# An encoder layer with 16384 experts on eight cores: the weight casts in rows of 2 KB, one store moved in its queue, a third one-hot buffer

## Chip, cores and metric

The kernel runs on one Trainium2 chip, on 8 cores, one batch element (2048 tokens of width 1024) on each core. The metric is the device time in microseconds of the slowest core. No core talks to another; each reads and casts its own copy of the expert tables.

## What is computed

One layer, with float32 inputs (cut to what matters here; `mla` and `dilated` stand for the two attentions):

```
n = rms_norm(x, g_mix);  z = n @ w_in
h = x + concat(rms_norm(mla(z)), rms_norm(dilated(z))) @ w_out
# PEER: 8 heads, each picks 16 of 128*128 experts
xn = rms_norm(h, g_ffn);  q = (xn @ w_peer_q) in 8 heads x 2 halves of 64
v1, i1 = top_k(q_half1 @ keys1.T, 16);  v2, i2 = top_k(q_half2 @ keys2.T, 16)
cand = v1[:, None] + v2[None, :];  top, pos = top_k(cand, 16);  g = softmax(top)
a = gelu(xn . peer_u[expert]);  h += sum(g * a * peer_v[expert])
h += sigmoid(rms_norm(h) @ w_gate) * (p @ w_proj);  out = rms_norm(h)
```

The kernel evaluates the experts densely: for each block of 512 tokens, 128 slices of 128 experts are multiplied with `peer_u`, put through gelu, multiplied with a gate matrix that is zero where an expert was not picked, and multiplied with `peer_v`.

## The kernel before

**Stages.** (1) Projections and both keys and values, for 4 blocks of 512 tokens. (2) Dilated attention, 80 units `DU`. (3) Latent attention: 256 steps `("u", n)`, of which 64 belong to one block of 512 queries. When a block is through, its tail (`("t", b, ...)`: norms, output projection in eight pieces `wo`, the norm before the experts) is woven into the steps of the next block. (4) Experts: 4 blocks of 128 ticks. A tick `("h", n)` is one 128-expert slice of `peer_u` (line 910, eight matmuls of 512 columns), `("y", m)` is half a pair of slices of `peer_v` (line 925, eight matmuls), 17 ticks behind; `("g", k)` multiplies two slices with the gates.

**Order.** `order()` writes out one list, ORDER; PE, ACT, DVE and the SP queue all walk through it, each doing its part of every item. So each engine keeps the order of the list, and an engine that waits holds up everything behind. `cost()` gives the planner's costs by which side work is spread over ticks.

**Routing.** `route_steps()` gives the routing of one block of tokens: eight query pieces `pq` (weights through the ring `wring` of four), scores `sc`, top-k steps `l1`, `l2`, the lookup `lk`, and for each group of 128 tokens 16 one-hot steps `("oh", i, k)` on DVE (two tensor-tensor instructions, `onehot`) with 16 gate steps `("gm", i, k)` on PE (eight matmuls of 128 columns, line 897) that multiply the one-hots into gates; ACT copies the gates and stores them to `g_d`. Before, `gm k-1` stands behind `oh k`, and there are two one-hot buffers `OH`; `oh k` waits for `gm k-2`. Routing of block 0 stands among the attention steps from step 103 on and in the first ticks; routing of block b+1 (b = 0, 1, 2) stands among the ticks of block b.

**Casts.** The expert tables come as float32, 64 slabs each of 256 x 1024. GpSimd issues 128 DMAs (`cast`, line 596) from DRAM to DRAM that write them as bf16 to `u16_d` and `v16_d`. CASTS orders them in groups of 16: eight slabs of u, eight of v, enough for 16 ticks. Cast c waits until cast c-2 has landed, so two are in flight. The first 8 are paced by the projections, 20 by the dilated attention, 64 by the latent attention, and 36 by every third `y` of block 0. Three larger casts of other weights to `w16_d`, and the loads of `masks`, `wuq`, `wpp` and `pT`, stand in the same queue. `load_u(n)` for the first 128 slices and `load_v(k)` for the first 64 wait in the SP queue for their cast.

**The SP queue.** It issues all loads in the order of ORDER. `piece(n+4)` is issued at the item that uses piece n, and waits until PE has used piece n. At `("s", b)` it waits for the block's last norm and stores the residual (`h2_d`, 2 MB) and the normed tokens (`xn_d`, 1 MB); it loads `Ym` of the next block at step 120 after that store has landed, and the next block's tail writes `oT` only when the `xn_d` store has landed. For block 0, `("s", 0)` stands at the end of its tail, step 101, ahead of its query pieces (steps 103 to 105), which read `oT` as well.

```
if c >= 2:
    e.wait_ge(sig(f"cast{(c - 2) % 8}", 16), c - 2)
load(f"cast{c % 8}", c, (u16_d if kind == "u" else v16_d)[n], (u_d if kind == "u" else v_d)[n])
```

Of the kernel before, what the change touches and what calls it, by code (L numbers as in the profile page):

```python
# [18 lines left out]
NB = 4  # L19
# [67 lines left out]
TAIL += [("fa", 0), ("fb", 0), ("fn", 0), ("xn", 0), ("xn", 1), ("xn", 2), ("xn", 3)]  # L87

def route_steps():  # L90
    out = [("pq", 0, k) for k in range(8)] + [("sc", 0, k) for k in range(4)]

    def gates(i, k):
        out.append(("oh", i, k))
        if k:
            out.append(("gm", i, k - 1))
        if k == 15:
            out.append(("gm", i, 15))

    for i in range(4):  # L100
        chain = [("l1", i, k) for k in range(20)] + [("l2", i, k) for k in range(7)] + [("lk", i, k) for k in range(7)]
        for n, step in enumerate(chain):
            out.append(step)
            if i < 3 and 20 <= n < 24:
                out.append(("sc", i + 1, n - 20))
            if i and n == 4:
                out.append(("tr", i - 1, 0))
            if i and 7 <= n < 33:
                for k in range(16 * (n - 7) // 26, 16 * (n - 6) // 26):
                    gates(i - 1, k)  # L110
    out.append(("tr", 3, 0))
    for k in range(16):
        gates(3, k)
    return out
# [10 lines left out]
        return L2COST[step[2]]  # L125
    return COST[step[0]]

ROUTE = route_steps()
PLE = [("sq", k) for k in range(8)] + [("fn", 0), ("fr", 0)] + [("xn", k) for k in range(4)] + [("pg", j) for j in range(8)] + \
      [("fs", k) for k in range(4)] + [("ff", 0), ("fg", 0)] + [("fo", k) for k in range(4)]  # L130

# [8 lines left out]
def order():  # L140

    out = []
    first = [("r", 0) + s for s in ROUTE]
    acc = 0.0
    for n in range(257):
        out.append(("u", n))
        if n % 8 == 4 and n < 252:
            out.append(("q", n // 8 + 1))
        b, k = n // 64 - 1, n % 64 - 1
        if b >= 0 and n < 256 and 0 <= k < len(TAIL) and TAIL[k]:  # L150
            out.append(("t", b) + TAIL[k])
            if k == len(TAIL) - 1:
                out.append(("s", b))
        if 64 + len(TAIL) + 2 <= n < 256:
            acc += FRONT
            while first and acc > 0:
                acc -= cost(first[0][2:])
                out.append(first.pop(0))
        if n == 247:
            out.append(("x0",))  # L160
        if n:
            out.append(("v", n - 1))
    tail = [("t", 3) + s for s in TAIL if s]
    rest = spread(first, [cost(s[2:]) for s in first], AHEAD)
    for n in range(AHEAD):
        out.append(("h", n))
        if n == 20:
            out.append(("s", 3))
        for _ in range(2):
            if tail:  # L170
                out.append(tail.pop(0))
        out += rest[n]
    side = []
    for b in range(NB):
        steps = [("r", b + 1) + s for s in ROUTE] if b + 1 < NB else []
        ws = [cost(s[2:]) for s in steps]
        if b:
            steps += [("p", b - 1) + s for s in PLE]
            ws += [2.0] * len(PLE)
        side.append((steps, ws))  # L180
    early = AHEAD - 17
    sp0 = spread(side[0][0], side[0][1], early + 2 * (TICKS - AHEAD - 6))
    for m in range(early):
        if m == 0:
            out += [("g", k) for k in range(8)]
        elif m < 9:
            out.append(("g", 7 + m))
        elif 17 <= m < 25:
            out.append(("g", m - 1))
        out.append(("y", m))  # L190
        out += sp0[m]
    for b in range(NB):
        lo = 20 if b == 3 else 4
        sp = spread(side[b][0], side[b][1], TICKS - 2 - lo) if b else []
        for s in range(0 if b else AHEAD, TICKS):
            n = b * TICKS + s
            out.append(("h", n))
            if n % 2 == 1:
                out.append(("g", n // 2))
            out.append(("y", n - 17))  # L200
            if b == 0:
                k = early + 2 * (s - AHEAD)
                for steps in sp0[k:k + 2]:
                    out += steps
            elif 0 <= s - lo < len(sp):
                out += sp[s - lo]
    for m in range(NB * TICKS - 17, NB * TICKS):
        out.append(("y", m))
        j = m - (NB * TICKS - 16)
        if j >= 0 and j % 2:  # L210
            out.append(("p", 3, "sq", j // 2))
    out += [("p", 3) + s for s in PLE[8:]]
    return out
# [32 lines left out]
def build_pass(table, strict):  # L246
# [4 lines left out]
    def sig(name, step=1):  # L251
        if name not in sigs:
            sigs[name] = Sig(es.enter_context(nc.semaphore(name)), name, table, step)
        return sigs[name]
# [17 lines left out]
    u_d = din("peer_u", [64, 256, 1024])  # L272
# [22 lines left out]
    def at(off, n, dt=BF16):  # L295
        size = 2 if dt == BF16 else 4
        sl = big[:, off // 2:(off + n * size) // 2]
        return sl if dt == BF16 else sl.bitcast(dt)
# [31 lines left out]
    work = at(29696, 1024, F32).rearrange("p (j k) -> p j k", k=128)  # L330
    lkA = at(33792, 2048).rearrange("p (a m) -> p a m", m=128)
    lkB = at(37888, 2048).rearrange("p (a m) -> p a m", m=128)
    OH = [at(41984 + 4096 * k, 2048).rearrange("p (x n i t) -> p x n i t", x=2, i=128, t=2) for k in range(2)]
    Gst = [at(50176 + 8192 * k, 4096).rearrange("p (u n s t) -> p u n s t", u=16, s=8, t=2) for k in range(2)]
    wring = [at(66560 + 2048 * k, 1024).rearrange("p (c m) -> p c m", c=8) for k in range(4)]

# [255 lines left out]
    def _(h):  # L592
        e = Eng(h, strict)

        def load(name, key, out, in_):
            sig(name, 16).then_inc(h.dma_start(out=out, in_=in_), key)
# [15 lines left out]
        def cast(k):  # L612
            for _ in range(k):
                if casts:
                    c = casts.pop(0)
                    kind, n = CASTS[c]
                    if c >= 2:
                        e.wait_ge(sig(f"cast{(c - 2) % 8}", 16), c - 2)
                    load(f"cast{c % 8}", c, (u16_d if kind == "u" else v16_d)[n], (u_d if kind == "u" else v_d)[n])

        for b, gs_ in ((1, ("q1", "k1")), (2, ("cq1", "krs", "q1", "q3", "k1", "k3"))):
            for g in gs_:
# [36 lines left out]
    def _(h):  # L659
# [200 lines left out]
        def route(b, kind, i, k):  # L860
            if kind == "pq":
                pt = take(o_banks, ("pq", b, k))
                n = NPIECE["r", b, "pq", 0, k]
                e.wait_ge(sig(f"wr{n % 4}", 16), n)
                if b:
                    e.wait_ge(sig(f"xn{b % 2}", 16), b)
                else:
                    e.wait_ge(sig("xnm"), (0, 7))
                src = xn2[b % 2] if b else oT
                for c in range(8):  # L870
                    ins = h.matmul(pt, lhsT=wring[n % 4][:, c, :], rhs=src[:, c, :], start=c == 0, stop=c == 7)  # L871
                sig("piece").then_inc(ins, n)
            elif kind == "sc":
                g4, half = k // 2, k % 2
                pt = take(o_banks, ("sc", b, i, k))
                e.wait_ge(sig("qTp"), (b, 7))
                for q in range(4):
                    r0 = 64 * half
                    ins = h.matmul(pt[:, 128 * q:128 * q + 128], lhsT=qTp[r0:r0 + 64, 4 * g4 + q, 128 * i:128 * i + 128],
                                   rhs=keysT[r0:r0 + 64, :], start=True, stop=True)  # L880
                sig("sc").then_inc(ins, (b, i, k))
            elif kind == "tr":
                pt = take(o_banks, ("trr", b, i)).bitcast(BF16)
                e.wait_ge(sig("sel"), (b, i, 0))
                e.wait_ge(sig("sel"), (b, i, 1))
                e.wait_ge(sig("sel"), (b, i, 2))
                for x in range(3):
                    ins = h.transpose(out=pt[:, 128 * x:128 * x + 128], in_=sel[:, x, :], identity=ident)
                sig("trr").then_inc(ins, (b, i))
            elif kind == "gm":  # L890
                e.wait_ge(sig("oh"), (b, i, k))
                oh = OH[k % 2]
                for half in range(2):
                    pt = take(o_banks, ("gm", b, i, k, half)).rearrange("p (t n) -> p t n", t=4)
                    for q in range(4):
                        tp, t = 2 * half + q // 2, q % 2
                        ins = h.matmul(pt[:, q, :], lhsT=oh[:, 1, tp, :, t], rhs=oh[:, 0, tp, :, t], start=True, stop=True)  # L897
                    sig("gmm").then_inc(ins, (b, i, k, half))
# [333 lines left out]
    def _(h):  # L1232
# [301 lines left out]
                e.wait_ge(sig("sel"), (b, i, 2))  # L1534

        def onehot(b, i, k):
            oh = OH[k % 2]
            n = (b * 4 + i) * 16 + k
            if n >= 2:
                e.wait_ge(sig("gmm"), ((n - 2) // 64, (n - 2) // 16 % 4, (n - 2) % 16, 1))  # L1540
            if k == 0:
                e.wait_ge(sig("T3"), (b, i))
            io = iota2.unsqueeze(1).to_broadcast([128, 8, 128, 2])
# [224 lines left out]
```

## Time and profile before

| | |
|---|---|
| median of 3 runs | 3297.25 us (3293.54 to 3298.15) |
| the profiled execution | 3299.79 us |
| its span, core 2 (slowest) | 3297.9 us |
| spans of the other cores | 3267.2 to 3296.0 us |
| mean granted TensorE clock | 0.933 |
| PE busy | 2707.1 us, 82% |
| DVE busy | 2028.2 us, 61% |
| ACT busy | 1346.7 us, 41% |
| moved by DMA | 577.38 MB, mean 175 GB/s |

Projections run to about 215 us, the dilated attention to about 350, the latent attention to about 820, then the ticks. Shares of time are of the span of core 2. A DMA queue's share is the time of its packets, from start to end of each, as a share of 16 engines' time; packets that wait inside an engine count too, so it can pass 100%.

### The profile page before, as it was taken

How to read it: one execution, taken by the hardware profiler on the slowest of the kernel's cores; microseconds unless marked ns; L12 is line 12 of the kernel's file. 1: busy time of each engine (PE TensorE's matmuls, PEld its weight loads, DVE VectorE, ACT ScalarE, POOL GpSimd, SP SyncE). 2: the span in 40 equal slices, each digit the busy share in tenths (PEclk: the TensorE clock that was granted, in tenths of full speed). 3: DMA queues.
4: the chain of work that ended last, by engine and by line, in shares of the span. 5: the costliest groups of instructions: out<-in, count | busy, mean ns of one | idle time of the engine just before them, and what ended most of it. 6: DMA issues, size and time to landing. Idle time of an engine off the chain costs nothing.

```text
span 3297.9 us, 51577 instructions; the slowest of 8 cores (3267.2 to 3297.9 us)
## 1 busy us (share of the span) xinstructions
PE 2707.1 (82%) x15720; PEld 1308.3 (40%) x16008; DVE 2028.2 (61%) x5366; ACT 1346.7 (41%) x2507; POOL 79.9 (2%) x164
## 2 busy tenths in 40 slices
PE   5877775767656778888998898899899889999996
PEld 2336332333323334444444444344444434444442
DVE  5546422868677588886488887448888742233334
ACT  4559884777635123334233334323343432221222
POOL 1000000000000000000000000000000000000000
PEclk9988898989888899999999999999999999999998
DMA  8379998897767789999656676475666646655652
GB/s 175 72 167 109 142 116 164 112 154 145 179 166 178 178 207 221 222 228 213 204 174 188 187 215 192 135 238 168 198 192 205 190 156 221 191 189 177 200 168 68
DMA packets 289961, 577.38 MB, mean 175 GB/s; under 512 B 20320, under 2 KB 157920, under 8 KB 276576
## 3 DMA queue, kind: packets, MB, share of 16 engines
q1 hardware_dynamic: 149088, 424.83, 42.8%
q0 software_dynamic: 8512, 82.13, 19.8%
q10 hardware_dynamic: 132096, 67.11, 7.9%
q8 instruction: 139, 2.28, 0.3%
q14 instruction: 126, 1.03, 0.1%
HBM read 564.88 MB, written 164.63 MB: 221 GB/s over the span
## 4 chain that ended last, share of the span: by engine, by line
PE 47%; DVE 26%; issue 9%; DMA 9%; ACT 7%; SPq 1%; DVEq 1%; ACTq 1%; another core or an unknown queue 0%
PE p_all L910 17%; DVE s_all L1237 17%; PE p_all L925 16%; ACT s_all L978 7%; DMA s_all<-u 3%; PE p_all L897 2%; PE p_all L939 2%; PE p_all L680 2%; DVE s_all L1240 2%; DMA s_all<-w 2%; PE p_all L871 1%; DVE s_all L1455 1%; DVE s_all L1451 1%; DVE s_all L1457 1%; PE p_all L821 1%
## 5 line engine op out<-in xcount | busy, mean ns | idle before, releaser
L978 ACT ACTIVATE s_all<-p_all 128x256 bf16<-128x256 f32 (+5 forms) x2196 | 1148.3, 577 | 1800.3 <-PE p_all L910 945.1
L1237 DVE TENSOR_TENSOR s_all<-s_all 128x1024 bf16<-128x1024 bf16 (+11 forms) x1436 | 1117.0, 795 | 515.0 <-ACT s_all L978 358.1
L910 PE MATMUL p_all<-s_all 128*128 128x512 bf16 x3985 | 990.8, 390 | 52.0 <-DMA s_all<-u 42.7
L925 PE MATMUL p_all<-s_all 128*128 128x512 bf16 x4005 | 972.3, 384 | 44.2 <-DVE s_all L1237 23.3
L925 PEld LDWEIGHTS p_all<-s_all 128*128 128x128 bf16 x4096 | 404.2, 99 | 540.3 <-issue 72.6
L910 PEld LDWEIGHTS p_all<-s_all 128*128 128x128 bf16 x4096 | 398.0, 100 | 507.2 <-issue 96.9
L1237 DVE TENSOR_TENSOR s_all<-s_all,p_all 128x512 f32<-128x512 f32 (+1 forms) x304 | 217.2, 714 | 455.3 <-PE p_all L925 391.5
L897 PE MATMUL p_all<-s_all 128*128 128x128 bf16 x2048 | 175.4, 226 | 171.9 <-DVE s_all L1237 133.0
L897 PEld LDWEIGHTS p_all<-s_all 128*128 128x128 bf16 x2048 | 139.8, 100 | 249.6 <-issue 213.4
L978 ACT ACTIVATE s_all<-s_all 128x512 f32<-128x512 f32 (+4 forms) x228 | 138.8, 620 | 140.0 <-DVE s_all L1237 117.2
L833 PE MATMUL p_all<-s_all 128*128 128x65 bf16 x2048 | 110.5, 199 | 67.8 <-ACT s_all L978 61.0
L821 PE MATMUL p_all<-s_all 128*128 128x512 bf16 x461 | 151.9, 404 | 6.2 <-issue 2.7
L833 PEld LDWEIGHTS p_all<-s_all 128*128 128x128 bf16 x2048 | 91.6, 101 | 161.1 <-issue 146.0
L1240 DVE SCALAR_TENSOR_TENSOR s_all<-s_all 128x512 bf16<-128x512 f32 (+2 forms) x164 | 113.7, 746 | 46.7 <-ACT s_all L978 46.0
L1237 DVE TENSOR_TENSOR s_all<-p_all,s_all 128x512 bf16<-128x512 f32 (+2 forms) x136 | 82.1, 625 | 77.2 <-PE p_all L810 51.5
L680 PE MATMUL p_all<-s_all 128*128 128x512 bf16 x439 | 106.7, 391 | 5.3 <-DVE s_all L1240 2.5
L871 PE MATMUL p_all<-s_all 128*128 128x512 bf16 x251 | 61.1, 401 | 33.2 <-DMA s_all<-w 31.9
L939 PE MATMUL p_all<-s_all 128*128 128x512 bf16 x251 | 63.6, 396 | 18.5 <-DVE s_all L1240 12.0
L680 PEld LDWEIGHTS p_all<-s_all 128*128 128x128 bf16 x448 | 44.6, 100 | 66.6 <-issue 17.5
L857 PE MATMUL p_all<-s_all 128*128 128x512 bf16 x249 | 59.3, 381 | 13.7 <-DMA s_all<-w 5.1
L1375 DVE RECIPROCAL s_all<-p_all 128x4 f32<-128x4 f32 x32 | 5.8, 182 | 102.1 <-PE p_all L833 100.3
L1455 DVE FIND_INDEX8 s_all<-s_all 128x8 uint32<-128x128 f32 x256 | 68.4, 285 | 0.1
(103 smaller groups left out, 1269.9 us busy)
## 6 DMA issues: line engine op xcount, KB each, us to landing
s_all<-u SPq DMA_DIRECT2D x512, 256.0 KB, 4.0
s_all<-v SPq DMA_DIRECT2D x256, 512.0 KB, 5.1
gm<-s_all ACTq DMA_DIRECT2D x64, 1024.0 KB, 7.0
s_all<-gm SPq DMA_DIRECT2D x64, 1024.0 KB, 6.6
u<-peer_u POOLq DMA_DIRECT2D x64, 512.0 KB, 8.9
v<-peer_v POOLq DMA_DIRECT2D x64, 512.0 KB, 10.2
s_all<-w SPq DMA_DIRECT2D x96, 256.0 KB, 3.4
s_all<-xb SPq DMA_DIRECT2D x16, 512.0 KB, 10.8
```

Source lines behind the costliest of these rows:

```text
L680: ins = h.matmul(pt, lhsT=wt[:, c, :], rhs=hnT[b % 2][:, c, :], start=c == 0, stop=c == 7)
L821: ins = h.matmul(sp[:, 512 * k:512 * k + 512], lhsT=KT[:, hd, 128 * kt:128 * kt + 128], rhs=qb_sb[n // 8 % 2], start=True, stop=True)
L833: ins = h.matmul(acc[:, q, 0:65], lhsT=Pr[n % 3][:, 512 * k + 128 * q:512 * k + 128 * q + 128], rhs=Vaug[:, kt, hd, :], start=kp == 0 and ...
L871: ins = h.matmul(pt, lhsT=wring[n % 4][:, c, :], rhs=src[:, c, :], start=c == 0, stop=c == 7)
L897: ins = h.matmul(pt[:, q, :], lhsT=oh[:, 1, tp, :, t], rhs=oh[:, 0, tp, :, t], start=True, stop=True)
L910: ins = h.matmul(pt, lhsT=Ub[n % 4][:, c, :], rhs=xn2[b % 2][:, c, :], start=c == 0, stop=c == 7)
L925: ins = h.matmul(pt, lhsT=Vb[k % 4][:, s, :], rhs=aslots(G * 16 + s)[:, 0, :], start=s == 0, stop=s == 15)
L939: ins = h.matmul(pt, lhsT=wring[n % 4][:, c, :], rhs=xpT[:, c, :], start=c == 0, stop=c == 7)
L978: return h.activation(out=out, in_=in_, func=func, **kw)
L1237: return h.tensor_tensor(out=out, in0=in0, in1=in1, op=op)
L1240: return h.scalar_tensor_tensor(out=out, in0=in0, scalar=gcols[:, g:g + 1], in1=in1, op0=ALU.mult, op1=ALU.mult)
L1455: ins = h.max_index(out=ix[:, 0:8], in_max=v[:, 0:8], in_values=s)
```

## The change

Three edits. (a) Source and destination of each cast are read as two interleaved sets of rows: `"(a b) n -> b a n"` with b = 2, so the pattern has an outer dimension of 2 (even rows, odd rows), 128 rows at a stride of two rows, and rows of 1024 elements (4 KB read, 2 KB written). (b) `("s", 0)` is emitted behind the last query piece of block 0. (c) For blocks 1 to 3 there are three one-hot buffers, and `gm k-2` stands behind `oh k`; block 0 keeps two and a lag of one. The third buffer lies at byte 205824 of each partition, behind `RX`.

```diff
-def route_steps():
+def route_steps(b):
...
-        if k:
-            out.append(("gm", i, k - 1))
+        lag = 2 if b else 1
+        if k >= lag:
+            out.append(("gm", i, k - lag))
         if k == 15:
-            out.append(("gm", i, 15))
+            out.extend(("gm", i, j) for j in range(16 - lag, 16))
...
-ROUTE = route_steps()
+ROUTE = [route_steps(b) for b in range(NB)]
...
-            if k == len(TAIL) - 1:
+            if k == len(TAIL) - 1 and b:
                 out.append(("s", b))
...
                 out.append(first.pop(0))
+                if out[-1] == ("r", 0, "pq", 0, 7):
+                    out.append(("s", 0))
...
-    OH = [at(41984 + 4096 * k, 2048)... for k in range(2)]
+    OH = [at(41984 + 4096 * k if k < 2 else 205824, 2048)... for k in range(3)]
...
-                    load(f"cast{c % 8}", c, (u16_d if kind == "u" else v16_d)[n], (u_d if kind == "u" else v_d)[n])
+                    load(f"cast{c % 8}", c, (u16_d if kind == "u" else v16_d)[n].rearrange("(a b) n -> b a n", b=2),
+                         (u_d if kind == "u" else v_d)[n].rearrange("(a b) n -> b a n", b=2))
...
-                oh = OH[k % 2]
+                oh = OH[k % 3 if b else k % 2]
...
-            n = (b * 4 + i) * 16 + k
-            if n >= 2:
-                e.wait_ge(sig("gmm"), ((n - 2) // 64, (n - 2) // 16 % 4, (n - 2) % 16, 1))
+            n = i * 16 + k
+            if b and k >= 3:
+                e.wait_ge(sig("gmm"), (b, i, k - 3, 1))
+            elif b:
+                e.wait_ge(sig("gmm"), (b, i - 1, 15, 1) if i else (b - 1, 3, 15, 1))
+            elif n >= 2:
+                e.wait_ge(sig("gmm"), (0, (n - 2) // 16, (n - 2) % 16, 1))
```

## Rows read from the trace of the kernel before

**Rows 1.** The page: busy time of each engine, and the chain that ended last, by line.

```profile
PE 2707.1 (82%) x15720; PEld 1308.3 (40%) x16008; DVE 2028.2 (61%) x5366; ACT 1346.7 (41%) x2507; POOL 79.9 (2%) x164
...
PE p_all L910 17%; DVE s_all L1237 17%; PE p_all L925 16%; ACT s_all L978 7%; DMA s_all<-u 3%; PE p_all L897 2%; PE p_all L939 2%; PE p_all L680 2%; DVE s_all L1240 2%; DMA s_all<-w 2%; PE p_all L871 1%; DVE s_all L1455 1%; DVE s_all L1451 1%; DVE s_all L1457 1%; PE p_all L821 1%
```

**Rows 2.** What PE waited for, 455 to 820 us (total, times, longest).

```profile
PE p_all L871 <- DMA s_all<-w: 26.2, 1, 26.2
...
PE p_all L857 <- DMA s_all<-w: 5.1, 2, 3.7
```

**Rows 3.** The SP queue in order of time, 510 to 530 us (start, duration).

```profile
518.85 0.32 SPq L430 DMA_DIRECT2D h<-s_all  x1
519.22 3.87 SPq L430 DMA_DIRECT2D xn<-s_all  x1
523.18 3.88 SPq L430 DMA_DIRECT2D s_all<-w  x4
```

**Rows 4.** What PE waited for, 820 to 1434 us.

```profile
PE p_all L910 <- DMA s_all<-u: 30.3, 4, 15.6
...
PE p_all L925 <- DMA s_all<-v: 15.9, 3, 8.9
...
PE p_all L871 <- DMA s_all<-w: 5.7, 1, 5.7
```

**Rows 5.** What PE waited for, 1434 to 2720 us, routing of blocks 1 to 3.

```profile
PE p_all L897 <- DVE s_all L1237: 66.1, 29, 4.2
```

**Rows 6.** The same, 1648 to 2720 us, routing of blocks 2 and 3.

```profile
PE p_all L897 <- DVE s_all L1237: 56.6, 24, 4.1
```

**Rows 7.** DMA queues, 330 to 350 us, casts back to back (packets, MB, share).

```profile
DMA packets 134, 2.18 MB, mean 109 GB/s; under 512 B 65, under 2 KB 65, under 8 KB 65
...
q0 software_dynamic: 130, 2.13, 97.1%
```

**Rows 8.** DMA queues, 100 to 150 us, casts mostly alone: GB/s in 40 slices, the casts' queue.

```profile
GB/s 0 0 419 0 0 7 0 0 0 0 0 0 46 203 203 154 203 190 125 121 26 84 280 272 0 419 0 0 0 0 236 184 0 0 0 13 0 0 0 0
...
q0 software_dynamic: 128, 2.10, 30.1%
...
u<-peer_u POOLq DMA_DIRECT2D x5, 512.0 KB, 6.9
```

**Rows 9.** DMA queues, 2700 to 2720 us: one casting load of 128 rows.

```profile
q1 hardware_dynamic: 1265, 3.03, 48.0%
q0 software_dynamic: 144, 0.26, 9.1%
...
s_all<-pT POOLq DMA_DIRECT2D x1, 256.0 KB, 5.4
```

**Rows 10.** Casts as GpSimd issues them, 215 to 245 us; the first is cast 8.

```profile
220.63 0.50 POOL L596 DMA_DIRECT2D v<-peer_v  x1 [6.47 <-PE p_all L726]
239.67 0.49 POOL L596 DMA_DIRECT2D v<-peer_v  x1 [18.54 <-PE p_all L737]
```

**Rows 11.** GpSimd, 1555 to 1575 us: the last cast, 127.

```profile
1561.26 0.49 POOL L596 DMA_DIRECT2D v<-peer_v  x1 [22.15 <-PE p_all L925]
```

**Rows 12.** Line 925 alone: stretch, length, PE busy (count), weight loads (count), clock, DMA.

```profile
1060.00:1650.00 590.00, 248.51 (x993) 101.10 (x1016) 0.92 0.84 209
```

**Rows 13.** Engines by stretch: length, PE, PEld, DVE, ACT, POOL busy, clock, DMA share, GB/s.

```profile
240.00:820.00 580.00, 404.56 (x4086) 228.43 (x4145) 320.76 (x897) 428.97 (x568) 40.40 (x83) 0.89 0.92 134
820.00:1648.00 828.00, 634.63 (x3450) 303.47 (x3516) 592.24 (x1792) 296.37 (x705) 20.09 (x41) 0.91 0.80 200
```

**Rows 14.** DMA queues, 455 to 820 us.

```profile
q1 hardware_dynamic: 5736, 21.11, 24.5%
```

**Rows 15.** DMA queues, 820 to 1060 us, few casts.

```profile
q1 hardware_dynamic: 9936, 27.64, 41.3%
q10 hardware_dynamic: 22704, 11.54, 19.2%
```

**Rows 16.** The page: loads of v slices, size and time to landing.

```profile
s_all<-v SPq DMA_DIRECT2D x256, 512.0 KB, 5.1
```

More of the change, by code:

```diff
@@ L142, in order @@
     out = []
-    first = [("r", 0) + s for s in ROUTE]
+    first = [("r", 0) + s for s in ROUTE[0]]
     acc = 0.0
@@ L174, in order @@
     for b in range(NB):
-        steps = [("r", b + 1) + s for s in ROUTE] if b + 1 < NB else []
+        steps = [("r", b + 1) + s for s in ROUTE[b + 1]] if b + 1 < NB else []
         ws = [cost(s[2:]) for s in steps]
@@ L332, in build_pass @@
     lkB = at(37888, 2048).rearrange("p (a m) -> p a m", m=128)
-    OH = [at(41984 + 4096 * k, 2048).rearrange("p (x n i t) -> p x n i t", x=2, i=128, t=2) for k in range(2)]
+    OH = [at(41984 + 4096 * k if k < 2 else 205824, 2048).rearrange("p (x n i t) -> p x n i t", x=2, i=128, t=2) for k in range(3)]
     Gst = [at(50176 + 8192 * k, 4096).rearrange("p (u n s t) -> p u n s t", u=16, s=8, t=2) for k in range(2)]
@@ L1536, in onehot @@
         def onehot(b, i, k):
-            oh = OH[k % 2]
-            n = (b * 4 + i) * 16 + k
-            if n >= 2:
-                e.wait_ge(sig("gmm"), ((n - 2) // 64, (n - 2) // 16 % 4, (n - 2) % 16, 1))
+            oh = OH[k % 3 if b else k % 2]
+            n = i * 16 + k
[5 more added lines that the diff above has]
+                e.wait_ge(sig("gmm"), (0, (n - 2) // 16, (n - 2) % 16, 1))
             if k == 0:
```

## The prediction

> **What bounds the kernel now.** I read the page first. PE is busy 82% of the span, and the chain that ended last runs mostly over lines 910, 925 (the experts' matmuls) and DVE's line 1237 [rows 1]. So from 820 us on the experts set the time, with DVE's routing beside them. Then I read what PE waits for, stage by stage, because each edit aims at one such wait. Edit (b) aims at one stall of 26.2 us at a query piece [rows 2]: the SP queue issues the two stores of block 0 at 518.85 and 519.22 us, and only then, from 523.18 us, four pieces [rows 3], of which the first goes to the query projection. Edit (a) aims at loads that are slow beside casts: PE waits 30.3 us for u, 15.9 us for v and 5.7 us for a piece while casts are still being made [rows 4], and 5.1 us more before [rows 2]. Edit (c) aims at 66.1 us in which PE waits for one-hots in the routing of blocks 1 to 3 [rows 5].
>
> From 820 to 1648 us, where block 0's experts run, PE is busy 635 and DVE 592 of 828 us, and the DMA engines 80%; from 240 to 820 us the engines of DMA are busy 92%, mostly with casts [rows 13].
>
> The casts are on no chain now. Their reader is the SP queue: tick n of block 0 needs about cast n. The last one, 127, is issued at 1561.26 us [rows 11], and the last step that needs it, y 126, ends at 1650 us: from 1060 us on line 925 has then loaded 1016 weights, which is 127 steps of eight [rows 12].
>
> **Edit (a), where the sum is decided.** What matters is how long one cast takes, and over how many DMA engines it is spread. Now: in 20 us the casts' queue moved 2.13 MB in 130 packets, of which 65 are small ones that signal completion, so 65 carry 32 KB each [rows 7]; a cast writes 512 KB, so 16 such packets, one for each engine. A packet takes 97.1% x 20 x 16 / 65 = 4.8 us, and 30.1% x 50 x 16 / 64 = 3.8 us where casts are mostly alone [rows 8]. After the edit the outer dimension of the pattern is 2. The casts are cut today into 16 equal shares because one run of 262144 elements can be; loads that start with 128 partitions show 128 data and 16 small packets [rows 9], which is again 16 shares. If the cut is made along the outermost dimension, two halves can occupy only two engines, each with 128 rows. No transfer of this kernel has an outer dimension below 16 left after joining, so the rows agree with such a cut but don't test it. I take it as the likeliest, since every transfer here fits it.
>
> The Trainium skill (DMA: Bandwidth & Descriptors, section Why a DMA increments its semaphore by 16 and not by 1) states this as a rule: the engine count is the largest number up to 16 that divides the slowest dimension of both patterns, and a transfer issued by GpSimd on fewer engines takes consecutive ones from a cursor. By it a cast runs on two engines and the sum below is the forecast; with 16 engines the first rival holds. No run here shows it.
>
> Cost of a row: the load of pT casts 128 rows of 4 KB to 2 KB, the same size, and its packets took 9.1% x 20 x 16 = 29.1 us, or 0.23 us for each row [rows 9]. So 128 rows on one engine take 29.1 us. From issue to landing a cast alone takes 6.9 us, of which 3.8 us is its packet [rows 8], so 3.1 us is fixed: 32.2 us for a cast. That row was taken beside an SP queue at 48.0%. Lower bound: a DMA engine moves at most 419 / 16 = 26.2 GB/s [rows 8]; half a cast reads 524 KB, 20.0 us, with the fixed part 23.1 us. Upper bound: today's rate with two casts in flight on all engines, 8 x 4.8 + 3.1 = 41.3 us [rows 7]. Before 820 us the other queues are lighter (SP 24.5% [rows 14]) than after (SP 41.3% and ACT's stores 19.2% [rows 15]). So I take the mean of 23.1 and 32.2, 27.7 us, up to 820 us, and 32.2 us from there; both bounds stay for the range.
>
> Casts run in two chains, as cast c waits for c-2. The odd one starts with cast 9 at 239.67 us [rows 10] and needs 60 transfers to the end of cast 127. Up to 820 us it makes 580.3 / 27.7 = 20.9, so about 50 casts are through where today 92 are issued; the other 39.1 take 1257 us. Cast 127 lands at 2077 us. The SP queue, which waits for it, then issues the last v load (5.1 us [rows 16]), y 126 follows (2.0 us [rows 12]): 2084 us against 1650, a loss of 434 us. The pacing gates on y don't matter then, since the chains lag behind them. The ticks catch up with the casts at about tick 96 of block 0, and from there PE makes one tick per cast, some 16 us, of which the y needs 248.5 / 127 = 2.0 us [rows 12] and the h, of as many matmuls, as much; a lower clock would be hidden there. What stands before 820 us no longer counts for the time, as the chains start long before and don't wait for it: the 26.2 us of rows 2 and the waits of rows 4 are free. GpSimd issues a cast in 0.5 us [rows 10] and is busy 79.9 us in all [rows 1]; four times the descriptors cost nothing there.
>
> **Edit (b).** The two stores move past pieces 5 to 8 of the queries and the four that follow them, all in the SP queue; no other queue is passed. The stall of 26.2 us goes. Late next: piece 5 is issued only when piece 1 has been used, so a load of some 8 us shows in its place, and 18 us are won. Behind the stores now stand the load of Ym (step 120) and the next tail's write of oT (step 139), over 30 steps of at least 1 us later; a 23 us store is hidden there. If the casts pace the ticks, this gains nothing.
>
> **Edit (c).** PE gets one route step more of slack for 56.6 us of waits in blocks 2 and 3 [rows 6], 66.1 in all three [rows 5]. The mean wait is 2.3 us, about one step, but DVE stays nearly as full, so PE will wait at the next gate multiply instead. Bounds: 0 and 56.6; I take a third, 19 us. Block 1 is routed while the casts pace the ticks and counts nothing.
>
> **The sum.** What follows y 126 stays: 3297.9 - 1650 = 1648 us. 2084 + 1648 - 19 = 3713 us of span, 1.9 more for the profiled execution's own time, 2.5 less for the median of the runs: **3712 us**. With 23.1 us for a cast the landing is at 1626 us, and the casts are hidden; with 41.3 us it is at 2718 us, the time 4353 us. Both ends need an extreme throughout (engines at peak, or memory as crowded with four engines as with 16). Likeliest case's own range: 25.5 us per cast (lands 1770, time 3405) to 37 us (2460, time 4095).
>
> **Rivals.**
> - **Sixteen engines share the rows: faster.** Then a cast is eight rows on each engine, and a load no longer stands behind a 4.8 us packet but behind one of 0.23 us. It gains 18 us of edit (b), a third of the 57 us of waits for u, v and pieces [rows 2, 4], 19, and a third of the 66.1 us [rows 5], 22: 3297 - 59, about 3240 us. It decides wherever the cut is not along the dimension of 2. For it: nothing in the rows shows a transfer on fewer engines. Chance 0.27.
> - **Two engines, but hidden: faster.** Needs a cast of at most 23.5 us, so that cast 127 lands by 1643 us; that is the peak rate of rows 8 held for 1400 us while other queues use 24 to 60% of the engines. Also near 3240 us. Chance 0.04.
> - **The edit does nothing:** the pattern is joined back to one run, and packets stay at 32 KB. Stepping over every other row speaks against it. Gain of (b) and (c), 40 us: 3257 us. Chance 0.03.
> - **Both casts in flight share the same two engines.** Each then takes twice the rows: 2 x 24.6 + 3.1 = 52.3 us to 820 us (11.1 transfers), then 61.3 us for 48.9: the last lands at 3818 us, time near 5450. The bet against it is that successive transfers take different pairs. Chance 0.04.
> - A cast of about 24 us, where loss and gains cancel: 0.03 for no change; 0.01 for a small loss.
>
> **Chances.** A measurement tells 0.2%, 6.6 us, from no change. Two engines, casts late: 0.58, slower. With the shared pair and the small loss, slower is 0.63; no change 0.03; faster 0.27 + 0.04 + 0.03 = 0.34. As both signs hold much, the range has to reach from the fast cases, 3225, to 4100; outside are the shared pair (0.04), a tenth of the main case above, and some 0.05 below.
>
> **What would show it.** Right: casts take 27 to 33 us to land, two of 16 engines are filled per cast, GpSimd waits for a cast before nearly every one, the SP queue waits for casts from about 1400 us, PE idles before u and v loads until about 2080 us, and after that the stages are as before. The casts' queue shows data packets of 2 KB, 256 for each cast, instead of 16 of 32 KB. Packets of 32 KB would mean that edit (a) did nothing. Wrong: casts landing in under 12 us with 2 KB packets mean 16 engines; about 60 us, a shared pair. Edit (c) is right if the waits of PE at line 897 in the last two routings fall by a third, and (b) if the wait at line 871 near 520 us falls to 8 us.

## The result and the profile after

The changed kernel took 3813.80 us (median of all 5 runs; the four that count for the ratio lie from 3807.58 to 3826.63 us) against 3297.25 us: 1.1563 times the time before, 95% interval 1.154 to 1.1585. Predicted were 3712 us. Ratios, intervals and ranges here and below leave out runs in which one die ran at a disturbed clock. Its profiled execution took 3807.58 us, with a span of 3805.7 us on core 7.

The page, with the rows that answer to [rows 1]:

```profile
PE 2773.9 (73%) x16008; PEld 1321.3 (35%) x16008; DVE 2028.8 (53%) x5366; ACT 1346.1 (35%) x2507; POOL 153.5 (4%) x164
...
q0 software_dynamic: 268608, 83.04, 15.6%
...
DMA v<-peer_v 19%; DMA u<-peer_u 17%; PE p_all L929 13%; PE p_all L914 13%; DVE s_all L1241 9%; ACT s_all L982 5%; PE p_all L684 2%; PE p_all L943 2%; DVE s_all L1244 1%; DMA s_all<-vd 1%; PE p_all L901 1%; PE p_all L825 1%; DMA s_all<-u 1%; PE p_all L837 1%
...
u<-peer_u POOLq DMA_DIRECT2D x64, 512.0 KB, 30.8
v<-peer_v POOLq DMA_DIRECT2D x64, 512.0 KB, 27.6
```

PE does the same work and is busy 73% in place of 82% of a longer span. The casts, which were on no chain, are now 36% of the chain that ended last. The kernel's lines have moved by 3 or 4: 910 is 914, 925 is 929, 897 is 901, 1237 is 1241, 596 is 599.

The busy share of the DMA engines shows the same directly. Two stretches (length, PE, PEld, DVE, ACT, POOL busy, clock, DMA share, GB/s), the first with two casts in flight, the second with cast 127 alone:

```profile
123.50:126.30 2.80, 1.85 (x9) 0.57 (x8) 2.15 (x4) 2.65 (x2) 0.00 (x0) 1.00 0.25 51
2130.00:2142.00 12.00, 3.23 (x15) 1.27 (x13) 6.11 (x34) 0.60 (x1) 0.00 (x0) 0.75 0.14 27
```

0.25 of 16 engines is four, 0.14 is a little over two.

What the SP queue waited for in all, and what PE waited for from 820 to 2160 us:

```profile
SPq L65 <- DMA u<-peer_u: 661.4, 30, 101.1
...
SPq L65 <- DMA v<-peer_v: 119.3, 8, 30.0
```

```profile
PE p_all L914 <- DMA s_all<-u: 485.9, 42, 93.7
PE p_all L901 <- ACT s_all L982: 75.0, 47, 11.8
PE p_all L929 <- DVE s_all L1241: 37.5, 11, 22.2
```

The SP queue, which had no wait for a cast among those listed before, stands 781 us before casts, and behind it PE lacks u slices for 486 us. The last casts as GpSimd issues them (start, duration, idle before):

```profile
2078.89 2.11 POOL L599 DMA_DIRECT2D v<-peer_v  x2 [32.13 <-DMA v<-peer_v]
2112.72 1.06 POOL L599 DMA_DIRECT2D v<-peer_v  x1 [31.72 <-DMA v<-peer_v]
```

(The first row is two casts, 125 and 126.) Cast 127 is issued at 2112.72 us, not at 1561.26 [rows 11], and takes 30.0 us. From cast 10 on every cast of this core is issued 0.7 to 0.9 us after cast c-2 has landed, so the chains never wait for anything else. The chain that ended last, from 1700 to 2160 us, is almost all casts:

```profile
by line: DMA v<-peer_v 49.1%; DMA u<-peer_u 49.1%; issue 2.1%; PE p_all L914 1.5%; PE p_all L929 1.1%; DMA s_all<-u 0.8%; PE p_all L883 0.2%; POOLq L65 0.1%; SPq L433 0.1%; SPq L65 0.0%
```

Line 929 alone has loaded 1016 weights, up to y 126, by 2160 us, not by 1650 [rows 12] (columns as there):

```profile
1060.00:2160.00 1100.00, 255.03 (x1016) 103.41 (x1016) 0.76 0.56 129
```

The stages after (columns as in [rows 13]):

```profile
820.00:1200.00 380.00, 241.56 (x1234) 111.56 (x1232) 245.95 (x756) 122.00 (x288) 22.20 (x21) 0.83 0.70 173
1200.00:1650.00 450.00, 196.06 (x988) 89.65 (x985) 184.93 (x582) 75.05 (x190) 32.95 (x32) 0.74 0.54 116
1650.00:2160.00 510.00, 240.70 (x1123) 106.06 (x1123) 149.84 (x418) 78.95 (x195) 32.77 (x31) 0.74 0.53 126
2160.00:3806.00 1646.00, 1503.99 (x7572) 702.12 (x7568) 986.84 (x2466) 504.19 (x1081) 1.67 (x3) 0.96 0.60 183
```

From 1200 to 2160 us PE is busy 44% to 47% of the time, and its granted clock falls to 0.74; the y steps of line 929 still take 2.0 us each (255.03 / 127). From 2160 us on the kernel needs 1646 us where it needed 1648. So the whole loss, 2160 - 1650 = 510 us, lies ahead of y 126. These two are the slowest core of each; in the mean of the eight cores the stage after y 126 takes 1642.2 us for 1647.2.

### The profile page after: what moved, and what is told of

Same layout as the page of the kernel before. It is cut to its first block, busy times and chain, and to the rows that moved or that the text cites. A ratio compares the mean times of both kernels' runs of the same rounds, so it can differ in the third digit from the quotient of the medians.

```text
span 3805.7 us, 51841 instructions; the slowest of 8 cores (3767.1 to 3805.7 us)
## 1 busy us (share of the span) xinstructions
PE 2773.9 (73%) x16008; PEld 1321.3 (35%) x16008; DVE 2028.8 (53%) x5366; ACT 1346.1 (35%) x2507; POOL 153.5 (4%) x164
## 3 DMA queue, kind: packets, MB, share of 16 engines
q0 software_dynamic: 268608, 83.04, 15.6%
q10 hardware_dynamic: 132096, 67.11, 6.4%
## 4 chain that ended last, share of the span: by engine, by line
DMA 38%; PE 36%; DVE 13%; issue 6%; ACT 5%; another core or an unknown queue 1%; SPq 1%; DVEq 0%; ACTq 0%; POOL 0%; POOLq 0%
DMA v<-peer_v 19%; DMA u<-peer_u 17%; PE p_all L929 13%; PE p_all L914 13%; DVE s_all L1241 9%; ACT s_all L982 5%; PE p_all L684 2%; PE p_all L943 2%; DVE s_all L1244 1%; DMA s_all<-vd 1%; PE p_all L901 1%; PE p_all L825 1%; DMA s_all<-u 1%; PE p_all L837 1%
## 5 line engine op out<-in xcount | busy, mean ns | idle before, releaser
L914 PEld LDWEIGHTS p_all<-s_all 128*128 128x128 bf16 x4096 | 404.8, 102 | 993.4 <-issue 600.5
L929 PEld LDWEIGHTS p_all<-s_all 128*128 128x128 bf16 x4096 | 406.5, 100 | 549.8 <-issue 90.1
L901 PEld LDWEIGHTS p_all<-s_all 128*128 128x128 bf16 x2048 | 143.4, 101 | 253.4 <-issue 212.0
L837 PEld LDWEIGHTS p_all<-s_all 128*128 128x128 bf16 x2048 | 90.9, 101 | 147.8 <-issue 133.6
L599 POOL DMA_DIRECT2D u<-peer_u x64 | 67.8, 1060 | 1030.9 <-DMA u<-peer_u 653.6
L599 POOL DMA_DIRECT2D v<-peer_v x64 | 67.8, 1059 | 920.9 <-DMA v<-peer_v 579.7
L684 PEld LDWEIGHTS p_all<-s_all 128*128 128x128 bf16 x448 | 45.1, 101 | 68.0 <-issue 19.7
## 6 DMA issues: line engine op xcount, KB each, us to landing
u<-peer_u POOLq DMA_DIRECT2D x64, 512.0 KB, 30.8
v<-peer_v POOLq DMA_DIRECT2D x64, 512.0 KB, 27.6
```

Of the source, the lines that this page charges most:

```text
L684: ins = h.matmul(pt, lhsT=wt[:, c, :], rhs=hnT[b % 2][:, c, :], start=c == 0, stop=c == 7)
L837: ins = h.matmul(acc[:, q, 0:65], lhsT=Pr[n % 3][:, 512 * k + 128 * q:512 * k + 128 * q + 128], rhs=Vaug[:, kt, hd, :], start=kp == 0 and ...
L914: ins = h.matmul(pt, lhsT=Ub[n % 4][:, c, :], rhs=xn2[b % 2][:, c, :], start=c == 0, stop=c == 7)
L929: ins = h.matmul(pt, lhsT=Vb[k % 4][:, s, :], rhs=aslots(G * 16 + s)[:, 0, :], start=s == 0, stop=s == 15)
```

## The experiments

Theory: a cast has two engines because the pattern's outer dimension is 2, and the two chains of casts pace block 0. Rivals: the short rows are what is slow; all casts share one limit; the other two edits take part; or the ticks themselves are slower.

**1. Only the casts' edit** on the kernel before.

```diff
+    ...[n].rearrange("(a b) n -> b a n", b=2)   # source and destination of each cast
```

> Only the casts' pattern is changed (outer dimension 2); the store and the one-hots are as before. Theory, two engines for each cast: all of the loss is here, as the casts pace block 0. 3800 to 3850 us, 1.153 to 1.167 of before; casts take 23 to 37 us to land, cast 127 is issued near 2110 us. Rival, the three edits together lose (the moved store or the later gates make part of the loss): under 3700 us.

Measured: 1.1582 times before (1.1559 to 1.1605), runs from 3821 to 3826 us. The casts' edit makes all of the loss. With the other two edits the ratio is 1.1563, and the two intervals overlap; but in the profiles the stage after y 126 takes 1650.9 us in the mean of the cores without them and 1642.2 with them, 9 us less. In this profile the casts took 31.2 us (u) and 28.0 (v) to land.

**2. Only the store and the one-hots**: the changed kernel with the cast line of before.

> The moved store and the three one-hot buffers, casts as before. Theory: the 26.2 us wait of PE at the query pieces falls to about 8, the one-hots give little (the changed kernel needed 1646 us after step y 126, 1648 before): 3270 to 3285 us. Rival, both edits pay as forecast: 3250 to 3262 us. Rival, either edit hurts: over 3297 us.

Measured: 0.9935 (0.992 to 0.995), so some 21 us faster. At the query pieces PE waits 9.3 us in two times, where it waited 26.2 [rows 2]. What PE waited for, 455 to 820 us:

```profile
PE p_all L874 <- DMA s_all<-w: 9.3, 2, 8.9
```

**3. The same rows, outer dimension 16**, on the changed kernel.

```diff
-    ...rearrange("(a b) n -> b a n", b=2)
+    ...rearrange("(a b) n -> b a n", b=16)
```

> The changed kernel with b = 16 in place of b = 2: the same rows of 2 KB, an outer dimension of 16. Theory, the outer dimension sets the number of engines: casts land in 5 to 10 us, none is late, 3230 to 3270 us, and no slower than the kernel with only the store and the one-hots. Rival, the short rows or their descriptors are what costs (four times as many rows as runs today need, and GpSimd needs 1.06 us to issue one): casts land in over 20 us and the time stays over 3700 us.

Measured: 0.9926 (0.9899 to 0.9952). Rows of 2 KB are not slow by themselves: the casts land in 10.3 and 10.4 us. The queue has 39232 packets, 272 for a cast: 256 rows and 16, and no empty ones. The rival fell. The u slices' casts in this run (from issue to landing, shortest, median, longest):

```profile
DMA to landing us min/median/max: 5.2/10.4/30.7
```

**4. Two engines, four casts in flight.**

```diff
-    if c >= 2: e.wait_ge(sig(f"cast{(c - 2) % 8}", 16), c - 2)
+    if c >= 4: e.wait_ge(sig(f"cast{(c - 4) % 8}", 16), c - 4)
```

> The changed kernel, but cast c waits for cast c-4 instead of c-2: four casts in flight. Theory, each cast fills two engines of its own: four fill eight, a cast still lands in 25 to 40 us, but one is done every 7 to 10 us, so none is late: 3240 to 3300 us. Rival, all casts share one pair of engines or another common limit of about 72 GB/s: landing doubles to 55 us or more and the time stays within 3750 to 3850 us.

Measured: 3337 and 3342 us. Nearly all of the loss is gone, though each cast is slower still (37.6 us for v, median, for 27.6). So casts don't share one pair: four of them fill more engines than two. But 40 us remain above the kernel before, outside what was expected. What ACT waited for from 820 to 1600 us in this run:

```profile
ACT s_all L982 <- PE p_all L914: 215.0, 100, 25.4
ACT s_all L982 <- DMA gm<-s_all: 117.9, 11, 18.5
```

With 16 engines for a cast (experiment 3) the second wait is 19.8 us. A gate store has over 2000 packets (132096 for 64 stores); if they lie on all 16 engines, it lands only when those that the casts fill have served their part. From 820 to 1434 us they landed in 8.0 us before (median), in 8.5 in experiment 3, in 30.1 here. And cast 127 landed here at 1637 us, ahead of y 126, which ended at 1690. In the changed kernel it was 24.7 us:

```profile
gm<-s_all ACTq DMA_DIRECT2D x16, 1024.0 KB, 24.7
```

**5. Two engines, large packets.** Outer dimension 2, runs of 16 rows.

```diff
-    ...rearrange("(a b) n -> b a n", b=2)
+    ...rearrange("(a b c) n -> b a (c n)", b=2, c=16)
```

> The changed kernel, casts with an outer dimension of 2 but runs of 16 rows (32 KB written, as large as today's packets). Theory, the outer dimension alone makes the loss: two engines for each cast, over 20 us to landing, 3780 to 3900 us. Rival, short rows on few engines are the slow thing and large packets restore the rate: landing under 15 us, below 3350 us.

Measured: 1.1075 (1.1043 to 1.1108), runs from 3645 to 3663 us. The queue has 22848 packets, 144 a cast: 16 of 32 KB, 14 x 8 nearly empty and 16. Two engines are slow with large packets too, so the outer dimension makes most of the loss. But 160 us of it come from the short rows, which the theory had not counted; it expected at least 3780 us and missed. Landing of v casts here, and of the changed kernel's u slices and this one's, 820 to 1434 us:

```profile
DMA to landing us min/median/max: 22.0/24.0/38.0
```

```profile
s_all<-u SPq DMA_DIRECT2D x76, 256.0 KB, 7.6
```

```profile
s_all<-u SPq DMA_DIRECT2D x58, 256.0 KB, 19.1
```

With 32 KB packets the cast keeps its 24 us and the u load beside it takes 19.1 us; with 2 KB packets the u load takes 7.6 us and the cast 28 to 31. The Trainium skill (DMA: Bandwidth & Descriptors, section Queues, rings and completion order) says that an engine takes the queues in turn, one packet at a time. Both figures agree with that, as the queue with the larger packets would then get more of the engine. Here the casts were the chain, so large packets were better for the whole.

**6. Outer dimension 4.**

```diff
+    ...rearrange("(a b) n -> b a n", b=4)
```

> The changed kernel with b = 4: rows of 2 KB, an outer dimension of 4. Theory, four engines for each cast: 64 rows on each engine, 64 x 0.16 to 0.23 + 3 us = 13 to 18 us alone, up to 25 beside other loads; two in flight give one cast each 7 to 12 us, so nearly hidden: 3260 to 3350 us. Rival, the loss does not scale with the engines: over 3500 us.

Measured: 3307 and 3312 us; casts land in 19.7 us (u) and 18.8 (v). Its queue has 137536 packets, 1040 a cast: 256 rows, 12 x 64 nearly empty and 16. Landing times by outer dimension 2, 4 and 16: 30.8, 19.7 and 10.4 us for u. At 4 the loss is nearly hidden, as the last cast is issued at 1571 us. Gate stores still take 22.1 us.

**7. The store alone.**

> The kernel before with only the store of block 0 moved behind the query pieces. Theory: PE's wait of 26.2 us falls to about 9, all of the 0.65% of the pair of edits is this one: 3278 to 3286 us. Rival: the stores are hidden anyway or collide later, 3292 to 3300 us.

Measured: two runs, 3279.8 and 3281.2 us, against 3293.7 to 3310.6 of before beside them (median 3298.6): 18 us faster, with no interval. PE's wait for pieces from 455 to 820 us is 5.8 us at the query pieces:

```profile
PE p_all L873 <- DMA s_all<-w: 5.8, 3, 3.3
```

**8. The one-hots alone.**

> The kernel before with only the third one-hot buffer and the lag of two in blocks 1 to 3. Theory: the wait is moved, not removed, as DVE is as late as before: 3290 to 3300 us, no change that can be told. Rival, a third of the 66 us is won as forecast: 3270 to 3280 us.

Measured: 0.9969 (0.9956 to 0.9981), 10 us faster: at the edge of what the theory gave (3290 to 3300 us, no change that can be told), and half of the gain that the rival gave. The wait that the edit aims at, from 1434 to 2720 us [rows 5]:

```profile
PE p_all L898 <- DVE s_all L1238: 61.7, 14, 5.6
```

The waits are half as many (14 for 29) and nearly as long in sum. DVE is as late as before, and PE meets it less often but for longer. The gain does lie in this stage (after y 126 the mean of the cores is 1638.5 us for 1647.2), but the wait fell by only 4 us; where the rest comes from is open.

**9. Casts 5 to 7 behind the masks.** In the changed kernel the masks landed 46.4 us after issue, and DVE waited for them. What was waited for, 200 to 360 us:

```profile
DVE s_all L1241 <- DMA s_all<-masks: 36.2, 1, 36.2
```

They stood in GpSimd's queue behind casts 6 and 7, whose rows fill four engines.

```diff
-    (2, ("cq1", "krs", "q1", "q3", "k1", "k3"))   # a cast at each
+    (2, ("cq1", "krs", "q1"))
     ...
     load("c_mask", 0, masks, masks_d[:, :])
+    cast(3)
```

> The changed kernel, but casts 5 to 7 are issued behind the load of the masks in GpSimd's queue. Theory: the masks landed 46.4 us after issue because their packets stood behind two casts' 128 rows on four engines of the same queue; now they land within 25 us, DVE's wait of 36.2 us for them goes, the chain of casts starts earlier, and the time falls by 20 to 40 us, to 3775 to 3795 us. Rival, the masks' delay did not reach the end, since casts pace the kernel however early the attention starts: 3805 to 3820 us.

Measured: 1.1546 (1.1494 to 1.1598), runs from 3807 to 3819 us, the same as the changed kernel. The masks landed in 11.0 us and DVE's wait was gone, but the odd chain still began at 260.99 us (265.13 in the changed kernel), since cast 8 had to wait for those held back. The latent attention ended 5 us sooner (814 us for 819), and the end didn't move. My expectation missed, and its rival, that casts pace the kernel however early the attention starts, held.

**10. Only the rows, outer dimension 16**, on the kernel before.

> The kernel before with only the casts' rows of 2 KB, spread with an outer dimension of 16; store and one-hots as before. Theory: short packets on all engines take some of PE's waits for u and w away but not many, since the casts still fill the engines: 3280 to 3295 us, a gain of 0.1 to 0.5%. Rival, the packet size is worth nothing: 3295 to 3301 us.

Measured: 0.9939 (0.9914 to 0.9964), 20 us faster, somewhat more than expected. With experiment 2 it doesn't add up: the two gains would give 0.987, and experiment 3, which has both, 0.9926 (0.9899 to 0.9952). Why they overlap is open.

**11. Eight casts ahead.** The changed kernel, with eight casts issued at once behind the first loads.

```diff
+    cast(8)
     for b, gs_ in ((1, ("q1", "k1")), ...
```

> The changed kernel with eight more casts ahead of the paced ones: eight are issued at once behind the first loads, at about 13 us instead of from 102 us on, so that 16 instead of 8 are in front of the masks. Theory, the two chains of casts set the end and a cast is worth the chains' pace, 15.6 us: eight casts earlier, less some 30 us for slower first loads and masks, end block 0 about 95 us sooner: 3690 to 3750 us. Rival, the time is set by what happens in the ticks (loads and stores slowed on the two busy engines), not by how many casts are through at 820 us: 3790 to 3820 us.

Measured: 1.1382 (1.134 to 1.1424), runs from 3745 to 3777 us. The gain on the changed kernel is some 55 us, less than the 95 worked out, and the time lies just above what was expected, but the way there is telling. The masks now stood behind 16 casts, and DVE waited 81.8 us for them. The casts of the attention, paced by it, had to wait until 302.39 us:

```profile
302.39 1.10 POOL L599 DMA_DIRECT2D u<-peer_u  x1 [31.24 <-PE p_all L732]
```

That is cast 16, which the changed kernel issued at 359.03 us. So the chain was 57 us ahead here. At cast 127 it was 29 us ahead (2083.34 for 2112.72), and this profiled span ended 30 us sooner; in the mean of the cores y 126 ended 44 us sooner. All that although the latent attention ended 41 us later (860 us for 819). The rival, that the ticks set the time and not the count of casts, fell.

## Why the prediction was right, and where it was off

**Two engines for each cast: right.** The packets (2064 a cast), the busy share (0.14 for one cast, 0.25 for two), the landing times by outer dimension (experiments 3 and 6) and four in flight (4) show it. By the rule of the Trainium skill (DMA: Bandwidth & Descriptors, section Why a DMA increments its semaphore by 16 and not by 1) the engine count is the largest up to 16 that divides the outer dimension of both patterns; the packet counts for outer dimensions of 2, 4 and 16 agree with it. The rival of 16 engines, and that of one shared pair, fell.

**The direction, and what bounds the kernel: right.** The casts take over the chain, the SP queue waits for them, and after y 126 nothing is lost. The SP queue's waits for casts began as forecast: 21.9 us from 1200 to 1300 us, 148.5 from 1400 to 1500.

**The size was 102 us short** (3814 for 3712), because terms of the sum were mis-sized. The profiled span is 3805.7 against the 3713 of the sum, 93 us; the other 9 us are the way from that span to the median, which here went up. The 93 us are:

- The start of the chain. Taken from [rows 10] as 239.67 us for cast 9; it was 265.13. Casts 6 and 7 of the first eight (26.6 and 42.9 us to landing) were still in flight when the masks were to load, at 205.96 us, and cast 7 landed at 248 us, after the time at which cast 9 had started before. The masks and the gates behind them came late too; what each of the two costs is open, as in experiment 9 other casts were held back. The prediction had taken the pacing up to 240 us as unchanged. 25 us.
- The time of a cast. 60 transfers from 265.13 to 2142.7 us are 31.3 us each, against 30.6 in the sum. 40 us. The term for the time up to 820 us was too low: the odd chain made 18 transfers from 265.13 to 811.99 us, 30.4 us each for 27.7. After it 42 transfers took 31.7 us each for 32.2, but that is an average of two kinds: casts issued from 820 to 1200 us landed in 35.4 us (mean), those from 1200 us on in about 29. The shortest took 22.7 us. Experiment 5 shows that much of the spread is a matter of packet size: with 32 KB packets a cast keeps its 24 to 25 us.
- From the landing of cast 127 to the end of y 126: 17 us, not 7. 10 us.
- The one-hots. 19 us were counted behind y 126 and 2 came between these two cores (1646 for 1648), 5 to 9 in the means of the cores. 17 us. The step "I take a third" failed: in the last two routings the waits were 12 for 24, but 52.0 us in sum for 56.6. Alone the edit gives 10 us over three blocks (experiment 8), where 22 were taken.

**The lower bound was luck.** It reads the 419 GB/s of [rows 8] as what 16 engines can move. But a slice there is 1.25 us wide, and 512 KB / 1.25 us is 419 GB/s: it is one whole cast, booked in one slice, while its packets take 3.8 us, and it counts the bytes written, where the bound counts those read. That 23.1 us came so near the shortest cast measured, 22.7 us, is chance, and so is part of the 27.7 us that was averaged from it. The cost of a row was taken too high for a cast alone: with cast 127 alone the queue had 149 packets in 12 us on two engines, 0.16 us each for 0.23.

**The store: right in size.** 18 us forecast for a kernel that casts don't pace, 18 measured (experiment 7, two runs), and PE's wait fell to 5.8 us there, where 8 were expected. That it gives nothing in the changed kernel was not tried apart; experiment 1 leaves no room for much, as the one-hots already account for its 9 us.

**"GpSimd issues a cast in 0.5 us":** it needs 1.06 us for its 2064 packets, 0.84 for 1040 and 0.56 for 272. That costs nothing here, as GpSimd is busy 4% of the span.

**The first rival's price** (3240 us if 16 engines share the rows) was too low: experiment 3 gives some 3273 us, 0.9926 of before.

## What to carry to other kernels

Before you reshape a DMA's pattern, look at its outermost dimension: in these runs the engines were dealt out along it, and a 2 there meant two of 16 engines. Count packets in the profile to see it, or read the busy share in a stretch with one transfer; here 16 in place of 2, with the rest of the change as it was, turned a loss of 16% into a gain of 0.7%. Work that is off every chain has a slack you can compute: the casts had room for 23.5 us each, and at 31 us they were the kernel. In a queue shared with slow transfers, whatever stands behind them can wait too: the masks landed in 46.4 us behind two casts, in 11.0 without them.

## What the runs showed of the hardware

The 40 us of experiment 4 above the kernel before may lie there: ACT's wait for these stores is 117.9 us from 820 to 1600 us, for 24.1 before. That was not tried apart.
